# First output products in the turn of the last two heads, and a new deal of weight splits

## Chip, cores, metric

One Trainium2 chip; the program runs on eight NeuronCores at once, each with its own 256 of the 2048 rows and no traffic between cores. A time is device microseconds (us) of the slowest core. PE is TensorE, DVE VectorE, ACT ScalarE, POOL GpSimd, SP SyncE, which only issues DMAs.

## What is computed

Two post-norm layers: A (8 heads of low-rank latent attention) and B (16 heads in a sliding window, over one shared key and value projection).

```python
def _mla_mixer(x, ...):                      # layer A
    ...
    o = _mla_attention(q_nope, q_rope, k_nope, k_rope, v).reshape(B, S, A_WIDTH)
    return (o * jax.nn.silu(gate)) @ w_o

def _swa_sink_mixer(x, k_band, v_band, ...): # layer B
    ...
    p = e / (jnp.sum(e, axis=-1, keepdims=True) + jnp.exp(sink - m))
    o = jnp.einsum('bnhgqk,bnkhd->bnqhgd', p, v_band).reshape(B, S, B_WIDTH)
    return (o * jax.nn.silu(gate)) @ w_o

x = _layer_norm(DEEPNORM_ALPHA * x + y, ln_gain[layer], ln_bias[layer])
```

## The kernel before

Every float32 operand is kept as two parts, high (a rounding, written by ACT) and low (the rest, written by DVE). `product` (L74) is three matmuls, high by high, low by high and high by low. So each weight tile costs an ACT copy (`w_high`, or by halves `w_high_half`) and a DVE subtraction (`w_low`, `w_low_half`) before PE may use it. Weight tiles stand in a ring; `w_split` counts those whose low part is done, in order, and `w_ready(eng, m)` waits for tile m. Tiles 0 to 7 are layer A's output weights, one per head, 24 to 31 layer B's.

A core works on three row blocks (i = 0 to 2) of 128 rows, the last two its own. Each engine's program is one fixed list; engines meet only at semaphores. In layer A, PE, ACT and DVE all walk one list, `STEPS` (`attention_steps`). For head h and row block i: S is a 512-key tile of scores on PE (DVE takes its maximum), E its exponential on ACT, N the inverse of the sum on DVE, after which POOL scales the probabilities (`normalise`). T(h, kt) turns a 128-key tile by PE transposes; ACT copies the high part and DVE subtracts the low one, which frees its PSUM bank; three banks go round, so T number n waits for the low part of T number n-3. PV(h, kt) multiplies the turned tile with the values. O(h), on DVE, multiplies the head's sum with its gate. T and PV of head h run beside the scores of head h+1. After the last scores the list ends

```python
... T(6,15) PV(6,12) PV(6,13) PV(6,14) T(7,0) PV(6,15) T(7,1) T(7,2) O(6) T(7,3) PV(7,0) T(7,4) PV(7,1) ...
... T(7,15) PV(7,12) PV(7,13) PV(7,14) PV(7,15) O(7)
```

with nothing between the PVs of the last head but transposes. The same stretch carries "fill": ACT's list `HIGH_FILL` and DVE's `LOW_FILL` give, for each kt of PV(7, kt), one extra piece, `("w", m, half)` for half a weight tile or `("g", h)` for the split of head h's gated output (`gated_head_high`, `gated_head_low`; `g_split` counts them). What didn't fit follows the list: the gated outputs of heads 6 and 7, then tiles 3 to 7 (`EARLY` = 3).

`output_a(seq, k, n)` is one product of the output projection: head k, half n of the columns, one row block; `ORDER` takes block 1 first, in banks 0 and 1, which held score tiles. PE puts head 0's two products before PV(7,13) and PV(7,15) and does heads 1 to 7 after PV(7,15), each behind its `w_ready` and `g_split`. Then come the other row blocks, layer norms, transposes (`turn_rows`) and layer B's projections.

Layer B works on eight pairs of heads in a pipeline over n (L884 and on for PE): scores, a softmax on DVE, ACT and POOL, transposes (`swa_turn`, high and low parts `swa_turn_high`, `swa_turn_low`), values (`swa_values`), and the gated result: `values_low` on ACT, `gating` on DVE, `gated_high` on ACT, `gated_low` on DVE (the last three pairs; POOL does the earlier ones). The output products (`output_b`) of the pairs that are done are put between the steps. Weight tiles 28 to 31 are split around the last pairs: ACT by `TURNS`, DVE by `LOWS` and `HALVES`. ACT loads the table of its square root once, `preload_act_table_set` (L1261), at n = 10. On DVE n = 10 and 11 read

```python
n = 10: swa_turn_low(6) gating(5) gated_low(5) w_low(29) w_low(30) w_low(31)
n = 11: swa_turn_low(7) gating(6) gated_low(6)      then gating(7) gated_low(7)
```

Of the kernel before, what the change touches and what calls it, by code (L numbers as in the profile page):

```python
# [24 lines left out]
S = 2048  # L25
# [107 lines left out]
def build(nc, x_t, x_rows_in, w_kv_a, w_own, gains, key_turn_in, key_table_in, key_mask_in, query_mask_in, w_u, w_up, w_ring, w_kv,  # L133
# [151 lines left out]
    def w_ready(eng, m):  # L285

        eng.wait_ge(w_split, m + 1)

    HIGH_FILL = [(), ("w", 1, 0), ("w", 1, 1), ("g", 0), ("w", 2, 0), ("w", 2, 1), ("g", 1), ("g", 2), (), ("g", 3), ("g", 4), (),  # L290
                 ("g", 5)]
    LOW_FILL = [(), (), (), ("w", 1, 0), ("w", 1, 1), ("g", 0), ("w", 2, 0), ("w", 2, 1), ("g", 1), ("g", 2), (), ("g", 3),
                ("g", 4), (), ("g", 5)]
    EARLY = 3
    LATE = range(PAIRS - 3, PAIRS)

    tile_bank = lambda n: bank[(2, 3, 6, 7)[n] if n < 4 else 2 + n % 2]
# [23 lines left out]
    with nc.Block() as block:  # L321
# [237 lines left out]
        def _(pe):  # L559
# [85 lines left out]
            def output_a(seq, k, n):  # L645
                row, cols = slice(ORDER[seq] * P, (ORDER[seq] + 1) * P), slice(n * CH, (n + 1) * CH)
                return product(nc, bank[2 * (seq % 2) + n][:, :], g_hi[:, k, row], g_lo[:, k, row],
                               w_hi[slot(k)][:, cols], w_lo[slot(k)][:, cols], k == 0, k == KD - 1)

            for st in STEPS:  # L650
                if st in (("PV", HA - 1, KBS - 3), ("PV", HA - 1, KBS - 1)):
                    pe.wait_ge(exp_done, last_exp)
                    w_ready(pe, 0)
                    pe.wait_ge(g_split, 1)
                    output_a(0, 0, int(st[2] == KBS - 1))
                if st[0] == "QN" or st[0] == "QR":
                    out_ = claim(st)
                    if st == ("QR", 0):
# [104 lines left out]
            rows = lambda t: slice(t * P, (t + 1) * P)  # L763
            for seq, t in enumerate(ORDER):
                need(pe, half_added, 2 * (seq - 1))
                for k in range(int(seq == 0), KD):
                    w_ready(pe, k)
                    if seq == 0:
                        pe.wait_ge(g_split, k + 1)
                    for n in range(2):  # L770
                        last = output_a(seq, k, n)
                        if k == KD - 1:
                            last.then_inc(half_done, 1)
                    if seq == BLOCKS - 1 and k < KD - 1:
                        last.then_inc(w_used, 1)
                    if seq == BLOCKS - 1 and k == 5:
                        turn_rows(1, ORDER[1])
                if seq == 1:
                    turn_rows(0, ORDER[0])
# [141 lines left out]
        def _(act):  # L921
# [148 lines left out]

            def gated_head_high(h):
                act.wait_ge(gated_done, h + 1)
                act.wait_ge(score_done, last_exp)
                copy(g_hi[:, h, :], gate[:, h, :]).then_inc(g_hi_done, 1)

            for st in STEPS:
                if st in HIGH:
                    n = UNIT[st]
                    act.wait_ge(work_done, n + 1)  # L1080
                    b = work_bank(st)
                    if st[0] == "K":
                        copy(k_hi[:, st[2] * CH:(st[2] + 1) * CH], b[:, :]).then_inc(work_hi, 1)
                    elif st[0] == "QN":
                        copy(q_hi[:, st[1] % 2, :], b[:, 0:NQ]).then_inc(work_hi, 1)
                    elif st[0] == "V":
                        dst = v_hi[:, 2 * st[2]:2 * st[2] + 2, :].rearrange("p a n -> p (a n)")
                        copy(dst, b[:, :]).then_inc(work_hi, 1)
                    else:
                        _, h, kt = st  # L1090
                        i0 = max(0, kt - FIRST)
                        dst = last_hi[:, P:] if i0 == BLOCKS - 1 else pt_hi[kt % PT][:, i0 * P:]
                        copy(dst, b[:, i0 * P:NQ]).then_inc(work_hi, 1)
                elif st[0] == "RH":
                    h = st[1]
                    act.wait_ge(rq_sum, h // 2 + 1)
                    rotated = rot_q[h % 2 * ROPE:(h % 2 + 1) * ROPE, 1, :]
                    copy(qr_hh[0:ROPE, h % 4, :], rotated).then_inc(rq_hi, 1)
                    copy(qr_hh[ROPE:, h % 4, :], rotated).then_inc(rq_hi, 1)
                elif st[0] == "E":  # L1100
                    _, h, i, kb = st
                    b = block_no(h, i)
                    if kb == 0:
                        act.wait_ge(neg_done, b + 1)
                        need(act, sum_done, b - 1)
                    nc.scalar.activation(prob_of(b, kb * CH, kb * CH + width(i, kb)), bank[kb][:, 0:width(i, kb)], ACT.Exp,  # L1106
                                         bias=nmax[:, b % 2:b % 2 + 1], scale=SCALE,
                                         accum_out=sums[:, b % 2, kb:kb + 1]).then_inc(exp_done, 1)
                if st in (("V", 2, 6), ("V", 2, 7)):
                    w_high_half(0, st[2] - 6)  # L1110
                if st[0] == "PV" and st[1] == HA - 1 and st[2] < len(HIGH_FILL) and HIGH_FILL[st[2]]:
                    what, *of = HIGH_FILL[st[2]]
                    if what == "w":
                        w_high_half(*of)
                    else:
                        gated_head_high(*of)
                if st == ("E", 0, 1, NCH - 1):
                    act.wait_ge(line_made, 1)
                    nc.scalar.activation(line_sb[:, :], ps_of(0)[0:HB, 0:LINE], ACT.Copy, scale=-1.0).then_inc(line_copied, 1)
            for h in range(HA - 2, HA):  # L1120
                gated_head_high(h)
            for m in range(EARLY, KD):
                w_high(m)

            def root(row):
                act.wait_ge(mean_done, row + 1)
# [120 lines left out]
            for n in range(PAIRS + 4):  # L1247
                if 4 <= n < PAIRS + 4:
                    swa_turn_high(n - 4)
                if n >= 5:  # L1250
                    values_low(n - 5)
                if n - 5 in LATE:
                    gated_high(n - 5)
                if 1 <= n <= PAIRS:
                    query_high(n - 1)
                if 2 <= n < PAIRS + 2:
                    swa_softmax(n - 2)
                for m in TURNS.get(n, ()):
                    w_high(m)
                if n == PAIRS + 2:  # L1260
                    nc.scalar.preload_act_table_set("sqrt_and_others")  # L1261
            values_low(PAIRS - 1)
            gated_high(PAIRS - 1)

# [14 lines left out]
        def _(dve):  # L1279
# [134 lines left out]
            def gated_head_low(h):  # L1414
                dve.wait_ge(g_hi_done, h + 1)
                low(g_lo[:, h, :], gate[:, h, :], g_hi[:, h, :]).then_inc(g_split, 1)

            for st in STEPS:
# [49 lines left out]
                    tt(gate[:, h, :], ps_of(h)[:, 0:NQ], gate[:, h, :], ALU.mult).then_inc(gated_done, 1)  # L1469
                if st in (("V", 3, 6), ("V", 3, 7)):  # L1470
                    w_low_half(0, st[2] - 6)
                if st[0] == "PV" and st[1] == HA - 1 and st[2] < len(LOW_FILL) and LOW_FILL[st[2]]:
                    what, *of = LOW_FILL[st[2]]
                    if what == "w":
                        w_low_half(*of)
                    else:
                        gated_head_low(*of)
            for h in range(HA - 2, HA):
                gated_head_low(h)
            for m in range(EARLY, KD):  # L1480
                w_low(m)

            def add_half(row, t, x, bank0, n):
# [114 lines left out]
                low(gb_lo[:, n, :], gate_b[:, n, :], gb_hi[:, n, :]).then_inc(gb_split, 1)  # L1599

            LOWS = {1: (24,), 3: (25,), PAIRS + 1: (28,), PAIRS + 2: (29, 30, 31)}
            HALVES = {5: (26, 0), 6: (26, 1), 7: (27, 0), 8: (27, 1)}
            for n in range(PAIRS + 4):
                if 2 <= n < PAIRS + 2:
                    swa_minima(n - 2)
                if 1 <= n < 4:
                    query_low(n - 1)
                if 4 <= n < PAIRS + 4:
                    for b in range(2):  # L1610
                        swa_turn_low(n - 4, b)
                if n == PAIRS:
                    query_low(n - 1)
                if n >= 5:
                    gating(n - 5)
                if 2 <= n < PAIRS + 2:
                    for a in range(2):
                        swa_inverse(n - 2, a)
                if 4 <= n < PAIRS:
                    query_low(n - 1)  # L1620
                if n - 5 in LATE:
                    gated_low(n - 5)
                for m in LOWS.get(n, ()):
                    w_low(m)
                if n in HALVES:
                    w_low_half(*HALVES[n])
            gating(PAIRS - 1)
            gated_low(PAIRS - 1)
            dve.wait_ge(affine_b_in, 32)
# [132 lines left out]
```

## Time and profile before

| | us |
|---|---|
| three timed runs | 597.50, 597.52, 578.16 (median 597.50) |
| the profiled execution | 579.05 |
| its span on the slowest core, first to last instruction | 577.1 (the eight: 576.0 to 577.1) |
| PE, DVE, ACT, POOL busy in the span | 565.8, 392.5, 338.1, 167.0 |

All times inside the program are us from the start of this span, on the slowest core. Rows of a timeline give start, duration, engine, line, operation, output<-input, shape and count; a bracket is the idle time ahead and what ended it. Matmuls overlap: PE's real pace is the distance between two starts.

### The profile page before, as it was taken

To read this page: it belongs to the slowest core of one execution; us is meant where nothing else is said; L and a number is where in the kernel's file an instruction comes from. 1 tells how busy PE (TensorE), PEld (TensorE's weight loads), DVE (VectorE), ACT (ScalarE), POOL (GpSimd) and SP (SyncE) were. 2 spreads that over 40 slices of the span, in tenths; PEclk is the share of its full clock that TensorE was granted. 3 is DMA by queue.
4 is the path that set the end of the run, shared out by engine and by line. 5 is a ranking of instruction groups with operands and counts; after the bars stand their busy time and mean duration, and the time that the engine had idled before them with its cause. 6 is when DMAs were issued, how large, how long until landed. Compare 5 with 4: busy or idle time off the path is not lost.

```text
span 577.1 us, 9116 instructions; the slowest of 8 cores (576.0 to 577.1 us)
## 1 busy us (share of the span) xinstructions
PE 565.8 (98%) x3322; PEld 508.4 (88%) x3322; DVE 392.5 (68%) x758; ACT 338.1 (59%) x724; POOL 167.0 (29%) x220
## 2 busy tenths in 40 slices
PE   8999999999999999999999999999999999999994
PEld 6878899988898898998998988988887899999883
DVE  4888877155665755766656657557687598488986
ACT  5767667345564744635546647445684357699762
POOL 0002354221355331437212453311210000035630
PEclk9999999999999999999999999999999999999999
DMA  8959642000210200301101103007209497255002
GB/s 220 296 154 239 153 141 77 9 24 15 79 30 12 58 8 1 87 11 32 27 9 59 28 12 36 2 1 208 84 7 264 147 282 219 78 151 159 18 2 73
DMA packets 21418, 50.65 MB, mean 88 GB/s; under 512 B 2399, under 2 KB 8127, under 8 KB 21183
## 3 DMA queue, kind: packets, MB, share of 16 engines
q1 hardware_dynamic: 21231, 49.91, 31.7%
q8 instruction: 27, 0.44, 0.3%
q14 instruction: 16, 0.13, 0.1%
q10 hardware_dynamic: 144, 0.16, 0.1%
HBM read 45.87 MB, written 4.19 MB: 87 GB/s over the span
## 4 chain that ended last, share of the span: by engine, by line
PE 91%; DVE 4%; ACT 2%; DMA 1%; issue 1%; SPq 0%; DVEq 0%; ACTq 0%
PE bank L77 20%; PE bank L79 19%; PE bank L78 19%; PE bank L725 7%; PE bank L715 4%; PE bank L716 4%; PE bank L713 4%; PE bank L712 4%; PE bank L714 4%; DMA x_raw<-in_x_t 1%; PE bank L608 1%; PE bank L609 1%; PE bank L869 1%; DVE w_lo L1283 1%; PE bank L852 1%
## 5 line engine op out<-in xcount | busy, mean ns | idle before, releaser
L489 POOL TENSOR_SCALAR prob<-prob,rinv 128x512 f32<-128x512 f32 x88 | 56.9, 666 | 141.9 <-DVE rinv L1465 141.6
L1283 DVE TENSOR_TENSOR pt_lo<-bank,pt_hi 128x384 fp32r<-128x384 f32 (+1 forms) x120 | 64.9, 546 | 23.4 <-ACT pt_hi L922 20.9
L922 ACT ACTIVATE pt_hi<-bank 128x384 fp32r<-128x384 f32 (+1 forms) x120 | 57.4, 486 | 39.4 <-PE bank L725 38.6
L1449 DVE TENSOR_REDUCE mx<-bank 128x1 f32<-128x512 f32 x96 | 61.6, 653 | 26.3 <-PE bank L716 26.0
L1106 ACT ACTIVATE prob<-bank,nmax 128x512 f32<-128x512 f32 x88 | 57.8, 660 | 33.9 <-DVE nmax L1456 33.7
L725 PE MATMUL bank<-ident,prob 128*128 128x128 f32 x329 | 55.7, 273 | 0.4 <-DVE pt_lo L1283 0.3
L77 PE MATMUL bank<-pt_hi,v_hi 128*128 128x384 f32 (+1 forms) x120 | 48.9, 407 | 0.1
L725 PEld LDWEIGHTS bank<-ident,prob 128*128 128x128 f32 x329 | 41.0, 139 | 7.3 <-issue 2.9
L1283 DVE TENSOR_TENSOR w_lo<-w_raw,w_hi 128x1024 fp32r<-128x1024 f32 (+1 forms) x37 | 39.6, 1100 | 7.3 <-ACT w_hi L922 6.9
L922 ACT ACTIVATE k_hi<-bank 128x512 fp32r<-128x512 f32 x32 | 19.2, 602 | 39.9 <-PE bank L79 39.0
L79 PE MATMUL bank<-pt_hi,v_lo 128*128 128x384 f32 (+1 forms) x120 | 40.2, 335 | 0.0
L78 PE MATMUL bank<-pt_lo,v_hi 128*128 128x384 f32 (+1 forms) x120 | 39.9, 333 | 0.0
L712 PE MATMUL bank<-k_hi,q_hi 128*128 128x512 f32 x96 | 36.8, 383 | 0.0
L77 PE MATMUL bank<-xt_hi,w_hi 128*128 128x256 f32 x128 | 36.4, 284 | 0.0
L77 PE MATMUL bank<-up_hi,ckv_hi 128*128 128x256 f32 x128 | 36.3, 283 | 0.0
L79 PE MATMUL bank<-xt_hi,w_lo 128*128 128x256 f32 x128 | 36.2, 283 | 0.0
L716 PE MATMUL bank<-key_rot_mask,qr_lm 128*128 128x512 f32 x96 | 36.2, 377 | 0.0
L715 PE MATMUL bank<-key_rot,qr_hh 128*128 128x512 f32 x96 | 36.2, 377 | 0.0
L79 PE MATMUL bank<-up_hi,ckv_lo 128*128 128x256 f32 x128 | 36.2, 283 | 0.0
L78 PE MATMUL bank<-xt_lo,w_hi 128*128 128x256 f32 x128 | 36.2, 283 | 0.0
L713 PE MATMUL bank<-k_lo,q_hi 128*128 128x512 f32 x96 | 36.2, 377 | 0.0
L78 PE MATMUL bank<-up_lo,ckv_hi 128*128 128x256 f32 x128 | 36.2, 283 | 0.0
(237 smaller groups left out, 1658.9 us busy)
## 6 DMA issues: line engine op xcount, KB each, us to landing
w_raw<-in_w_ring SPq DMA_DIRECT2D x32, 512.0 KB, 5.3
x_raw<-in_x_t SPq DMA_DIRECT2D x32, 256.0 KB, 7.6
own_raw<-in_w_own SPq DMA_DIRECT2D x11, 512.0 KB, 4.3
bias_line<-line_sb SPq DMA_DIRECT2D x5, 576.0 KB
u_raw<-in_w_u SPq DMA_DIRECT2D x8, 320.0 KB, 3.7
bias<-bias_line SPq DMA_DIRECT2D x8, 256.0 KB, 3.6
up_raw<-in_w_up SPq DMA_DIRECT2D x4, 448.0 KB, 4.4
x_own<-in_x_rows SPq DMA_DIRECT2D x3, 512.0 KB, 11.4
```

The source lines that it names most:

```text
L77: nc.tensor.matmul(out, wh, ah, start=first, stop=False)
L78: nc.tensor.matmul(out, wh, al, start=False, stop=False)
L79: return nc.tensor.matmul(out, wl, ah, start=False, stop=last)
L712: nc.tensor.matmul(o, q_hi[:, s, rows], k_hi[:, keys], start=True, stop=False)
L713: nc.tensor.matmul(o, q_hi[:, s, rows], k_lo[:, keys], start=False, stop=False)
L715: nc.tensor.matmul(o, qr_hh[:, h % 4, rows], kr[:, keys], start=False, stop=False)
L716: nc.tensor.matmul(o, qr_lm[:, h % 4, rows], krm[:, keys], start=False, stop=True).then_inc(score_done, 1)
L725: last = nc.tensor.transpose(out_[:, i * P:(i + 1) * P], prob_of(block_no(h, i), kt * P, (kt + 1) * P), ident[:, :])
L922: copy = lambda out_, in_: nc.scalar.activation(out_, in_, ACT.Copy)
L1106: nc.scalar.activation(prob_of(b, kb * CH, kb * CH + width(i, kb)), bank[kb][:, 0:width(i, kb)], ACT.Exp, bias=nmax[:, b % 2:b % 2 + 1], s ...
L1283: return tt(dst, src, r(hi), ALU.subtract)
L1449: nc.vector.reduce_max(mx[:, block_no(h, i) % 2, kb:kb + 1], bank[kb][:, 0:width(i, kb)], AX.X).then_inc(max_done, 1)
```

## The change

Nothing is added to or taken from the computation; pieces are put elsewhere in the engines' lists.

- PE: head 0's two products go before PV(6,13) and T(7,3), and head 1's two take the places before PV(7,13) and PV(7,15). They wait for the exponentials of their own bank only.
- Head 0's gated split moves ahead: on ACT behind the exponential E(7,1,3), on DVE behind the maximum of S(7,2,1). Its fill places go to weight tile 3.
- Behind the last PV, DVE does tiles 4 and 5 before head 6's split, tile 6 before head 7's, then tile 7; ACT likewise.
- Band end: ACT's table load goes ahead of `gated_high(5)`; on DVE tiles 29 and 31 go by halves around `gated_low(5)` and `gating(6)`, and tile 30 stays whole.

```diff
+    HIGH_FILL = [(), ("w", 1, 0), ("w", 1, 1), ("w", 2, 0), ("w", 2, 1), ("g", 1), ("g", 2), (), ("g", 3), ("w", 3, 0), ("w", 3, 1),
+                 ("g", 4), ("g", 5)]
+    LOW_FILL = [(), (), (), ("w", 1, 0), ("w", 1, 1), ("w", 2, 0), ("w", 2, 1), ("g", 1), ("g", 2), (), ("g", 3), ("w", 3, 0),
+                (), ("w", 3, 1), ("g", 4), ("g", 5)]
+    OUT_FILL = {("PV", HA - 2, KBS - 3): (0, 0), ("T", HA - 1, 3): (0, 1),
+                ("PV", HA - 1, KBS - 3): (1, 0), ("PV", HA - 1, KBS - 1): (1, 1)}
...
             for st in STEPS:
-                if st in (("PV", HA - 1, KBS - 3), ("PV", HA - 1, KBS - 1)):
-                    pe.wait_ge(exp_done, last_exp)
-                    w_ready(pe, 0)
-                    pe.wait_ge(g_split, 1)
-                    output_a(0, 0, int(st[2] == KBS - 1))
+                if st in OUT_FILL:
+                    k, n = OUT_FILL[st]
+                    pe.wait_ge(exp_done, score_no(HA - 1, BLOCKS - 1, n) + 1)
+                    w_ready(pe, k)
+                    pe.wait_ge(g_split, k + 1)
+                    output_a(0, k, n)
...
-                for k in range(int(seq == 0), KD):
+                for k in range(2 if seq == 0 else 0, KD):
...
+                if st == ("E", HA - 1, 1, NCH - 1):
+                    gated_head_high(0)
...
+            gated_head_high(HA - 2)
+            w_high(4)
+            w_high(5)
+            gated_head_high(HA - 1)
+            w_high(6)
+            w_high(7)
...
+                if n == PAIRS + 2:
+                    nc.scalar.preload_act_table_set("sqrt_and_others")
                 if n - 5 in LATE:
                     gated_high(n - 5)
...
+                if st == ("S", HA - 1, BLOCKS - 1, 1):
+                    gated_head_low(0)
...
+            w_low(4)
+            w_low(5)
+            gated_head_low(HA - 2)
+            w_low(6)
+            gated_head_low(HA - 1)
+            w_low(7)
...
-            LOWS = {1: (24,), 3: (25,), PAIRS + 1: (28,), PAIRS + 2: (29, 30, 31)}
-            HALVES = {5: (26, 0), 6: (26, 1), 7: (27, 0), 8: (27, 1)}
+            LOWS = {1: (24,), 3: (25,), PAIRS + 1: (28,), PAIRS + 2: (30,)}
+            HALVES = {5: (26, 0), 6: (26, 1), 7: (27, 0), 8: (27, 1), PAIRS + 2: (29, 1)}
...
+                if n == PAIRS + 3:
+                    w_low_half(31, 0)
...
                 if n >= 5:
                     gating(n - 5)
+                if n == PAIRS + 2:
+                    w_low_half(29, 0)
+                if n == PAIRS + 3:
+                    w_low_half(31, 1)
```

## Rows read from the trace of the kernel before

**Rows 1.** Windows, core 3: us, PE busy (x count), granted clock, DMA share, GB/s.
```profile
434.10:444.70 10.60, 9.95 (x45) 1.00 0.99 258
444.70:540.00 95.30, 95.30 (x680) 1.00 0.56 167
```
**Rows 2.** Timeline of PE, 416 to 445 us.
```profile
416.70 0.33 PE L79 MATMUL bank<-pt_hi,v_lo 128*128 128x384 f32 x1
417.16 0.44 PE L77 MATMUL bank<-pt_hi,v_hi 128*128 128x384 f32 x1
...
418.43 0.32 PE L725 MATMUL bank<-ident,prob 128*128 128x128 f32 x1
...
420.23 0.30 PE L725 MATMUL bank<-ident,prob 128*128 128x128 f32 x1 [0.26 <-DVE pt_lo L1283]
...
434.10 0.40 PE L77 MATMUL bank<-w_hi,gated_hi 128*128 128x512 f32 x1
...
437.68 0.50 PE L77 MATMUL bank<-w_hi,gated_hi 128*128 128x512 f32 x1 [0.65 <-DVE w_lo L1283]
...
444.63 0.39 PE L77 MATMUL bank<-w_hi,gated_hi 128*128 128x512 f32 x1
```
**Rows 3.** Timeline of DVE, 409 to 442 us.
```profile
411.02 0.69 DVE L1449 TENSOR_REDUCE mx<-bank 128x1 f32<-128x512 f32 x1 [0.44 <-PE bank L716]
412.15 0.69 DVE L1449 TENSOR_REDUCE mx<-bank 128x1 f32<-128x512 f32 x1 [0.45 <-PE bank L716]
...
424.44 0.68 DVE L1283 TENSOR_TENSOR w_lo<-w_raw,w_hi 128x512 fp32r<-128x512 f32 x1
425.04 0.55 DVE L1283 TENSOR_TENSOR pt_lo<-bank,pt_hi 128x384 fp32r<-128x384 f32 x1
...
436.39 5.77 DVE L1283 TENSOR_TENSOR w_lo<-w_raw,w_hi 128x1024 fp32r<-128x1024 f32 x5 [0.39 <-ACT w_hi L922]
```
**Rows 4.** Timeline of POOL beside the last scores.
```profile
409.42 2.59 POOL L489 TENSOR_SCALAR prob_late<-prob_late,rinv 128x512 f32<-128x512 f32 x4 [4.69 <-DVE rinv L1465]
```
**Rows 5.** Timeline of ACT behind the last PV.
```profile
434.89 0.53 ACT L922 ACTIVATE gated_hi<-gate 128x384 fp32r<-128x384 f32 x1 [2.65 <-DVE gate L1469]
435.32 4.84 ACT L922 ACTIVATE w_hi<-w_raw 128x1024 fp32r<-128x1024 f32 x5
```
**Rows 6.** Line L383, 430 to 432 us: DMA issues of weight tiles 7 and 8.
```profile
L383 SPq DMA_DIRECT2D w_raw<-in_w_ring x2: 328/380/431, 431.1 to 431.5; - x2
...
DMA to landing us min/median/max: 5.1/5.6/6.2
```
**Rows 7.** Tile w_raw, 395 to 470 us: all its DMAs.
```profile
DMA to landing us min/median/max: 4.3/6.4/12.6
```
**Rows 8.** Timeline, DVE's end of the first layer norm and PE's transposes of it.
```profile
448.66 1.28 DVE L1508 SCALAR_TENSOR_TENSOR y_rows<-y_rows,rstd,affine_a 128x1024 f32<-128x1024 f32 x1
...
455.52 1.03 PE L760 MATMUL bank<-ident,y_rows 128*128 128x128 f32 x8
```
**Rows 9.** Timeline of DVE, band pairs.
```profile
543.85 1.20 DVE L1283 TENSOR_TENSOR w_lo<-w_raw,w_hi 128x512 fp32r<-128x512 f32 x1
...
554.10 3.49 DVE L1283 TENSOR_TENSOR w_lo<-w_raw,w_hi 128x1024 fp32r<-128x1024 f32 x3
557.57 1.29 DVE L1283 TENSOR_TENSOR ptb_lo<-bank,ptb_hi 128x512 fp32r<-128x512 f32 x2
```
**Rows 10.** Timeline of ACT, band end.
```profile
553.30 0.42 ACT L922 ACTIVATE gated_b_hi<-gate_b 128x256 fp32r<-128x256 f32 x1 [1.63 <-DVE gate_b L1595]
...
555.64 1.28 ACT L1261 ACT_TABLE_LOAD   x1
556.93 1.09 ACT L922 ACTIVATE ptb_hi<-bank 128x512 fp32r<-128x512 f32 x2
```
**Rows 11.** Timeline of PE, band end.
```profile
558.10 0.39 PE L79 MATMUL bank<-w_hi,gated_b_lo 128*128 128x512 f32 x1
558.91 0.50 PE L869 MATMUL bank<-ptb_hi,vs 128*128 128x512 f32 x1 [0.43 <-DVE ptb_lo L1283]
```

More of the change, by code:

```diff
@@ L287, in w_ready @@
         eng.wait_ge(w_split, m + 1)
[L290 to L294, printed above, removed]
+    HIGH_FILL = [(), ("w", 1, 0), ("w", 1, 1), ("w", 2, 0), ("w", 2, 1), ("g", 1), ("g", 2), (), ("g", 3), ("w", 3, 0), ("w", 3, 1),
[4 more added lines that the diff above has]
+                ("PV", HA - 1, KBS - 3): (1, 0), ("PV", HA - 1, KBS - 1): (1, 1)}
     LATE = range(PAIRS - 3, PAIRS)
@@ L1072, in gated_head_high @@
                 act.wait_ge(gated_done, h + 1)
-                act.wait_ge(score_done, last_exp)
+                act.wait_ge(score_done, last_exp if h > 0 else score_no(HA - 2, BLOCKS - 1, NCH - 1) + 1)
                 copy(g_hi[:, h, :], gate[:, h, :]).then_inc(g_hi_done, 1)
@@ L1119, in _ @@
                     nc.scalar.activation(line_sb[:, :], ps_of(0)[0:HB, 0:LINE], ACT.Copy, scale=-1.0).then_inc(line_copied, 1)
[L1120 to L1123, printed above, removed]
+            gated_head_high(HA - 2)
[4 more added lines that the diff above has]
+            w_high(7)
             def root(row):
@@ L1259, in _ @@
                     w_high(m)
-                if n == PAIRS + 2:
-                    nc.scalar.preload_act_table_set("sqrt_and_others")
             values_low(PAIRS - 1)
@@ L1477, in _ @@
                         gated_head_low(*of)
[L1478 to L1481, printed above, removed]
+            w_low(4)
[4 more added lines that the diff above has]
+            w_low(7)
             def add_half(row, t, x, bank0, n):
@@ L1622, in _ @@
                     gated_low(n - 5)
+                if n in HALVES:
+                    w_low_half(*HALVES[n])
                 for m in LOWS.get(n, ()):
                     w_low(m)
-                if n in HALVES:
-                    w_low_half(*HALVES[n])
             gating(PAIRS - 1)
```

## Prediction

> **What bounds the kernel.** I read the windows by stage first, then PE's timeline where PE is not full, then the engine that each bracket names. From 444.70 to 540 PE has work in all 95.30 us, at a granted clock of 1.00 [rows 1]: there only PE's own instructions count, and the change moves none of them, so what PE gains before 444 reaches the end of the span. In 434.10 to 444.70 PE is busy 9.95 of 10.60 us [rows 1]. So the most that can be had is the sum of PE's few idle pieces, some 3 us of 577, and I price them one by one.
>
> PE's pace, the distance between starts, is the unit. From 437.68 to 444.63 PE runs ten products [rows 2]: 0.69 us each, 0.23 per 512-column matmul, so by columns 0.17 for 384 and 0.12 for 256. PV(6,13) is then 0.52, PV(6,14) 0.35. A matmul's shown duration overlaps the next start by some 0.15, so a bracket [0.26] or [0.65] stands for a lost pace of 0.41 or 0.80.
>
> *The turn.* The matmul at 416.70 ends PV(6,12); PE is free at 416.87, PV(6,13) starts at 417.16 and T(7,0) at 418.43 [rows 2]. Of these 1.56 us the two PVs need 0.87, and 0.69 are idle. T(7,0) can't be earlier, since it waits for a chain (last maximum, exponentials, sum, POOL's scaling). T(7,3), at 420.23, loses 0.41 to a low part [rows 2].
>
> *Behind the last PV.* Heads 1 and 2 run from 434.10, then head 3 waits 0.80 for tile 3's low part, the first of five on DVE, 1.15 each [rows 2, 3].
>
> *Band end.* The matmul at 558.10 leaves PE free at 558.33; the last pair's values start at 558.91, behind a low part of its turned probabilities [rows 11], which DVE does at 557.57, after three whole weight tiles (554.10, 3.49) [rows 9]: 0.58 lost.
>
> **The change part by part.** *Product (0,0) before PV(6,13).* It takes PE from 416.87 to 417.56; PV(6,13), ready at 417.16, and PV(6,14) follow until 418.43, when T(7,0) is ready. Cost 0. Below: nothing is gained here. Above: 0.69, if PE's order and not the chain sets T(7,0).
>
> *Product (0,1) before T(7,3).* 0.69, of which 0.41 fills the wait: +0.28 (bounds 0.28 and 0.69; lower needs a later T(7,3) anyway).
>
> *Head 0's split, early.* ACT is free for it after E(7,1,3). On DVE it stands between two maxima, where DVE idles 0.44, up to 411.02; the next idles 0.45, up to 412.15 [rows 3]. At 0.55, as a low part of this shape takes [rows 3], it delays nothing that isn't caught up: the maximum at 411.02 starts 0.1 late and ends before 412.15. But POOL scales probabilities from 409.42 for 2.59 [rows 4], and a half weight tile beside POOL's work took 1.20 [rows 9] against 0.68 [rows 3], 0.52 more. With 0.55 + 0.52 from 410.58 (411.02 less 0.44) it ends at 411.65, the maximum behind it, 0.65 on, at 412.30: the last maximum, and the whole chain to T(7,0), is 0.15 late. Bounds 0 and 0.5 (a stretch of twice 0.52, less what is caught up). I take +0.15, the row with the same two kinds of operands.
>
> The Trainium skill (SBUF — State Buffer, "Who interferes with whom") says that a VectorE instruction with two SBUF inputs and a GpSimd instruction that reads SBUF shut each other out for a whole instruction. By it the split would wait for one of POOL's four (0.65 each [rows 4]): 410.58 + 0.65 + 0.55 + 0.65 = 412.43, 0.28 late in place of 0.15, and the sum 0.13 smaller.
>
> *Fill.* Between T(7,6) and T(7,11) DVE had four half tiles and one gated split, and has the same after. The new halves of tile 3 come at PV(7,11) and PV(7,13), where DVE has nothing that PE needs soon; half a tile costs 0.60 of DVE (424.44 to 425.04 [rows 3]). DVE is full here, so the turn moves with T(7,3): 0.28 + 0.15 = 0.43 late, with no room to catch up. The places before PV(7,13) and PV(7,15) hold two products before and after: 0. If this cover fails (each half at its full 0.68, each low part at 0.55 and not 0.47), ten pieces make it 0.8 later.
>
> *Behind the last PV.* Start at 434.10 + 0.43 = 434.53. Twelve products, not fourteen, of 0.69: until 442.81 against 444.63, **1.8 gained**, if nothing waits. ACT: O(7) is done where `gated_high` of head 7 began, 434.89 [rows 5], now 435.3; tiles 4 and 5 (0.97 each) fit into the 2.65 idle ahead of it [rows 5], tiles 6 and 7 are done by 437.8. DVE from 435.2 with 1.15 a tile and 0.47 a split: tile 4 at 436.4 (PE wants it at 437.3), tile 5 at 437.6 (438.7), tile 6 at 439.2 (440.1), tile 7 at 440.8 (441.4). The smallest room is 0.6. Tile 7's DMA is issued behind T(7,15), at 431.1, with 5.1 to 6.2 to its landing [rows 6]: 437.7 at the latest, and ACT wants it at 436.8. Even 0.9 late it costs 0.3 or less.
>
> SP waits for the eighth `g_split`, now some 4 us later; behind it stand masks, layer B's affine rows and tile 9, none wanted before 460. The first layer norm waits for DMAs issued behind the last PV, and may not start earlier; it ended at 449.94, and PE turns its rows at 455.52 [rows 8], now 453.7: 3.8 of room. So the 1.8 stays.
>
> *Band end.* The table load (1.28 [rows 10]) moves into 1.63 of ACT's idle time ahead of 553.30 [rows 10]; `swa_turn_high(7)`, at 556.93 behind the load [rows 10], comes at 555.65. On DVE one whole tile and two halves remain ahead of `swa_turn_low(7)`, not three tiles: 553.3 + 0.6 + 0.35 + 0.6 + 1.15 = 556.0, held by ACT until 556.2, done at 557.45 instead of 558.8. PE wants it at 558.33: the wait of 0.58 goes. What is late next is the gated result of pairs 6 and 7, each half a tile of 31 later than it could be but ahead of PE by 0.2 or more. If the first half of tile 29 takes 1.20 beside POOL, `swa_turn_low` ends at 557.8, still in time, and pair 7 lags by 0.15. Bounds 0 and 0.75; I take **0.6**.
>
> Sum: 579.05 - 1.8 - 0.6 = 576.65, called **576.6**. The profiled execution's 579.05 agrees with the lowest run shown, 578.16, and lies 3.1% under the median of 597.50; the sum stands against the former, and its difference, 0.4%, is the same for the latter.
>
> **The rivals.** *DVE becomes the bound of the turn*: the 0.8 above. DVE's rows show it nearly without a pause there, which speaks for it; the distances between its rows, 0.60 and 0.47, are measured in that very stretch, against. 576.6 + 0.8 = 577.4.
>
> *The table load doesn't fit*: its idle place, 551.67 to 553.30, is 1.63 wide, so ACT may be held 0.35 longer than 1.28 before `gated_high(5)` is late. Held twice the shown 1.28 it would end at 554.23, and everything behind it is 0.9 later: `swa_turn_low(7)` ends at 558.35, the splits of pairs 6 and 7 are late by 0.5 and 0.15, and the band end gives nothing: 577.2. Against: before the change the next instruction starts at 556.93, 0.01 behind the load [rows 10].
>
> The Trainium skill (ScalarE: Activation LUTs, "What ACT_TABLE_LOAD costs") gives a switch 1283 ns and a drain of some 1380 ns more, by which the band's gain would go in just this way; the trace agrees with the first and shows no second.
>
> *The early products aren't covered*, the change not doing what it says: both cost 0.69 in place. 0.69 + 0.41 given back: 577.7.
>
> *Slower: tile 7 isn't there.* PE now wants it at 441.4, 2 us sooner, while its load starts no earlier and the DMA engines are at 0.99 [rows 1]; the slowest landing of a tile was 12.6 [rows 7]. Landed at 431.5 + 12.6 = 444.1, then 0.97, 1.2 and 0.1, PE starts head 7 at 446.4 and ends 1.4 later, 3.2 behind 444.63; less the band's 0.6 that is 581.7. It costs from a landing 6.5 us behind the issue on, and makes the kernel slower from 10 us. Against: tile 7 took 5.1 to 6.2, ahead of the loads that crowd the engines.
>
> **How the numbers follow.** Forecast 0.62; DVE the bound 0.14; table load 0.09; products not covered 0.10; tile 7 late 0.05. The forecast's low end has the turn at 1.95, the band at 0.75 and a run as far under 579.05 as 578.16 is: 575.4, rounded to 575.2. The high end takes in the three milder rivals with 577.7 and the same spread of 0.9: 578.6. Left out are the late tile and a little noise at each end. A measurement of this kernel can tell about 2%, 11.6 us; no case reaches that far, so within 2% gets 0.97, faster 0.01 for idle time that I don't see, slower 0.02, for a tile later still.
>
> **What would show it.** Right: PE without a bracket between 416.9 and 420.5 and behind the last PV, seq 0's last product ended near 442.8, the last pair's values started without a wait, PE's busy total unchanged at 565.8 within 1 us, the span near 574.7. Wrong: a bracket from w_lo before head 7 (tile or DVE late), the last maximum of head 7 later than 412.5 (POOL), T(7,14) waiting over 0.3 (DVE), `gated_high(5)` later than its input by over 0.1 (the table). The whole would be wrong if PE shows new idle time between 444 and 540, or a granted clock under 1.00 there.

## Result and profile after

The profiled execution of the changed kernel took 576.2 us, its span is 574.1 (the eight cores 572.6 to 574.1). Eleven runs of each kernel were timed on the first chip. The ratio is 0.9958, interval 0.9943 to 0.9972: 0.42% faster, 2.4 us of 579. It compares only the runs with the clock up on all cores, four of before and six of the change, since a kernel takes some 20 us more where a core's TensorE clock is granted at 0.81 in the first 174 us (594.8 us on core 0 of turn_only, below, 573.6 on its core 4); the medians of all eleven, 597.52 and 576.22, are not compared.

The windows of the changed kernel, core 7, behind the last PV and on. The columns are the window and its length, the busy time (and count) of PE, PE's weight loads, DVE, ACT and POOL, then as in [rows 1] the granted clock, the DMA share and GB/s:

```profile
434.28:442.47 8.19, 8.19 (x39) 6.76 (x37) 6.21 (x8) 3.77 (x5) 0.00 (x0) 1.00 0.98 224
442.47:538.00 95.53, 95.53 (x681) 90.78 (x680) 73.27 (x149) 65.33 (x132) 19.00 (x38) 1.00 0.61 175
```

PE has no idle left in the first stretch, which had 0.65 of it in [rows 1]; the second is full as before. PE's timeline, same core:

```profile
411.66 0.39 PE L718 MATMUL bank<-key_rot_mask,qr_lm 128*128 128x512 f32 x1
...
416.64 0.35 PE L79 MATMUL bank<-pt_hi,v_lo 128*128 128x384 f32 x1
416.82 0.40 PE L77 MATMUL bank<-w_hi,gated_hi 128*128 128x512 f32 x1
...
417.51 0.34 PE L77 MATMUL bank<-pt_hi,v_hi 128*128 128x384 f32 x1
...
418.39 0.29 PE L727 MATMUL bank<-ident,prob 128*128 128x128 f32 x1
...
419.68 0.48 PE L77 MATMUL bank<-w_hi,gated_hi 128*128 128x512 f32 x1
...
420.46 0.27 PE L727 MATMUL bank<-ident,prob 128*128 128x128 f32 x1
...
434.16 0.28 PE L79 MATMUL bank<-last_hi,v_lo 128*128 128x256 f32 x1
434.28 0.40 PE L77 MATMUL bank<-w_hi,gated_hi 128*128 128x512 f32 x1
...
442.24 0.39 PE L79 MATMUL bank<-w_hi,gated_lo 128*128 128x512 f32 x1
442.47 0.39 PE L77 MATMUL bank<-w_hi,gated_hi 128*128 128x512 f32 x1
...
551.60 1.08 PE L854 MATMUL bank<-ident,prob_b 128*128 128x128 f32 x8
...
556.17 0.39 PE L871 MATMUL bank<-ptb_hi,vs 128*128 128x512 f32 x1
...
566.60 0.39 PE L79 MATMUL bank<-w_hi,gated_b_lo 128*128 128x512 f32 x1
```

To be read against [rows 2, 11]: product (0,0) stands at 416.82, and T(7,0) still comes at 418.39 (418.43 before). Product (0,1) stands at 419.68, and T(7,3) starts at 420.46 without its bracket (420.23 before). The products behind the last PV run without one until 442.47 (444.63 before), and the last pair's values, at 556.17, follow without the [0.43].

DVE, around the last scores, behind the last PV and at the first layer norm, then at the band end; POOL's four scalings beside the last scores; ACT at the band end:

```profile
409.18 1.33 DVE L1455 TENSOR_REDUCE mx<-bank 128x1 f32<-128x512 f32 x2
410.43 0.70 DVE L1289 TENSOR_TENSOR gated_lo<-gate,gated_hi 128x384 fp32r<-128x384 f32 x1
411.05 0.68 DVE L1455 TENSOR_REDUCE mx<-bank 128x1 f32<-128x512 f32 x1
412.09 0.69 DVE L1455 TENSOR_REDUCE mx<-bank 128x1 f32<-128x512 f32 x1 [0.36 <-PE bank L718]
...
434.95 2.35 DVE L1289 TENSOR_TENSOR w_lo<-w_raw,w_hi 128x1024 fp32r<-128x1024 f32 x2
...
439.29 1.22 DVE L1289 TENSOR_TENSOR w_lo<-w_raw,w_hi 128x1024 fp32r<-128x1024 f32 x1
446.03 0.69 DVE L1497 SCALAR_TENSOR_TENSOR y_rows<-x_own,bank 128x512 f32<-128x512 f32 x1 [5.52 <-DMA affine_a<-in_ln_bias]
...
450.44 1.28 DVE L1518 SCALAR_TENSOR_TENSOR y_rows<-y_rows,rstd,affine_a 128x1024 f32<-128x1024 f32 x1
...
552.16 1.81 DVE L1289 TENSOR_TENSOR w_lo<-w_raw,w_hi 128x512 fp32r<-128x512 f32 x2
554.11 1.29 DVE L1289 TENSOR_TENSOR ptb_lo<-bank,ptb_hi 128x512 fp32r<-128x512 f32 x2
```
```profile
409.36 2.88 POOL L490 TENSOR_SCALAR prob_late<-prob_late,rinv 128x512 f32<-128x512 f32 x4 [4.72 <-DVE rinv L1471]
```
```profile
549.53 1.28 ACT L1259 ACT_TABLE_LOAD   x1
551.13 0.42 ACT L924 ACTIVATE gated_b_hi<-gate_b 128x256 fp32r<-128x256 f32 x1 [0.32 <-DVE gate_b L1605]
```

The same first layer norm in the kernel before, on DVE:

```profile
444.26 0.69 DVE L1487 SCALAR_TENSOR_TENSOR y_rows<-x_own,bank 128x512 f32<-128x512 f32 x1 [2.09 <-PE bank L79]
```

Head 0's split takes 0.70 beside POOL (0.55 alone, in [rows 3]), and POOL's four 2.88 for 2.59 [rows 4]; the maximum behind it still waits 0.36 for PE. The table load ends 0.32 before `gated_high(5)` has its input: it fits. The first layer norm starts at 446.03, 1.77 later than before: its wait now ends with the affine rows' DMA and not with PE. It ends at 451.72, and PE turns its rows at 453.35, so 1.63 of room is left.

### The profile page after: what moved, and what is told of

Its sections match the earlier page's. It is cut to its first block, busy times and chain, and to the rows that moved or that the text cites. A ratio compares the mean times of both kernels' runs of the same rounds, so it can differ in the third digit from the quotient of the medians.

```text
span 574.1 us, 9123 instructions; the slowest of 8 cores (572.6 to 574.1 us)
## 1 busy us (share of the span) xinstructions
PE 564.4 (98%) x3322; PEld 508.4 (89%) x3322; DVE 392.5 (68%) x761; ACT 337.9 (59%) x725; POOL 167.8 (29%) x220
## 4 chain that ended last, share of the span: by engine, by line
PE 95%; DMA 2%; SPq 1%; DVE 1%; ACT 1%; issue 0%; DVEq 0%
PE bank L77 21%; PE bank L79 21%; PE bank L78 21%; PE bank L727 7%; PE bank L717 4%; PE bank L718 4%; PE bank L714 4%; PE bank L716 4%; PE bank L715 4%; DMA x_raw<-in_x_t 2%; PE bank L871 1%; PE bank L854 1%; PE bank L610 1%; PE bank L609 1%; PE bank L839 1%; PE bank L840 1%
## 5 line engine op out<-in xcount | busy, mean ns | idle before, releaser
L716 PE MATMUL bank<-k_hi,q_lo 128*128 128x512 f32 x96 | 36.2, 377 | 0.0
```

The source lines that it names most:

```text
L716: nc.tensor.matmul(o, q_lo[:, s, rows], k_hi[:, keys], start=False, stop=False)
```

## Experiments

Three distances on PE are exact enough to tell tenths apart: from the start of the last score matmul (411.66 above) to that of the last PV matmul (434.16), to that of the last matmul of the first block's 16 products (442.24), and from the last transposes of the band (551.60) to the last matmul (566.60). The table gives their medians over the cores whose granted clock was 1.00 behind 174 us; single cores differ by at most 0.08.

| kernel | to last PV | to 16th product | band end |
|---|---|---|---|
| before | 22.24 | 32.65 | 15.68 |
| the change | 22.50 | 30.58 | 15.00 |
| turn_only | 22.51 | 30.59 | 15.68 |
| band_only | 22.24 | 32.65 | 14.99 |
| no_first | 22.51 | 31.27 | 14.98 |
| both_early | 22.92 | 31.01 | 14.99 |
| no_early | 22.26 | 31.69 | 14.98 |
| gap_back | 22.51 | 31.77 | 15.00 |
| old_tail | 22.50 | 31.57 | 14.99 |
| table_back | 22.51 | 30.59 | 16.30 |
| deal_back | 22.50 | 30.57 | 15.62 |

By it the turn gives 2.07, the band end 0.68, together 2.75; the two timed comparisons of the change give 2.4 (above) and 2.8 (after_again, below).

**One half of the change alone** (turn_only has the band end of before, band_only has the turn of before):

> Only the turn and the stretch behind the last PV are changed; the band end is as before. My theory, with the profile of the changed kernel: row block 1's last product ends near 442.5 as in the changed kernel (2.1 before 444.63), and the wait of 0.58 ahead of the last pair's values is back, so the span is 0.6 to 0.7 longer than the changed kernel's and about 2.1 to 2.3 shorter than before: ratio to before near 0.9962. Rival (the gain of the turn is lost between 444 and 540, and the change lives on the band end): span within 0.5 of before.

> Only the band end is changed; the turn is as before. Theory: the wait ahead of the last pair's values goes, PE ends 0.67 earlier, ratio to before near 0.9988, which an interval of some 0.0015 on either side will hardly tell from 1; the profile shows it in PE's timeline from 536 on. Rival (the band end brings the larger part): 1.5 us or more.

In the table each half does its own part and nothing of the other's. band_only timed at 0.9991 (0.9980 to 1.0002), 0.5 us against an expected 0.67, which the timing alone can't tell from no change. turn_only timed at 1.0229 (1.0209 to 1.0250): on this second chip it is slower, 612.08 to 598.47, though PE's distance is 2.06 shorter. On the two of its cores whose clock was never lowered the span was 573.6 and 573.9; on four others it was 609.0 to 609.8, at a mean granted clock of 0.90. That is the subject of the last group.

**The band end: table load and deal apart.** table_back leaves the deal and puts the table load back, deal_back the reverse (it takes `LOWS = {..., PAIRS + 2: (29, 30, 31)}` and no halves of 29 and 31):

```diff
-                if n == PAIRS + 2:
-                    nc.scalar.preload_act_table_set("sqrt_and_others")
                 if n - 5 in LATE:
                     gated_high(n - 5)
...
                 for m in TURNS.get(n, ()):
                     w_high(m)
+                if n == PAIRS + 2:
+                    nc.scalar.preload_act_table_set("sqrt_and_others")
```

> Only the table load goes back behind tiles 30 and 31. Theory (load and deal are needed together): the high parts of the last pair come 1.28 later, DVE's low parts end 0.4 to 0.5 behind PE's want, and the splits of the last two pairs lag as well: PE ends 0.6 to 0.9 later than in the changed kernel, counted from the start of the scores of the last pair. Rival (DVE's new deal alone brings the gain): less than 0.2 later.

> Only DVE's deal of tiles 29 to 31 goes back, the table load stays early. Theory: three whole tiles stand ahead of the last pair's low parts again, which end some 0.45 behind PE's want; PE ends 0.5 to 0.6 later than in the changed kernel, counted from the same start. Rival (the table load alone brings the gain): less than 0.2 later.

Timelines of table_back, core 3: ACT, then DVE, then PE.

```profile
554.64 1.28 ACT L1267 ACT_TABLE_LOAD   x1
555.94 1.09 ACT L924 ACTIVATE ptb_hi<-bank 128x512 fp32r<-128x512 f32 x2
```
```profile
556.57 1.29 DVE L1289 TENSOR_TENSOR ptb_lo<-bank,ptb_hi 128x512 fp32r<-128x512 f32 x2 [1.42 <-ACT ptb_hi L924]
```
```profile
557.91 0.50 PE L871 MATMUL bank<-ptb_hi,vs 128*128 128x512 f32 x1 [0.38 <-DVE ptb_lo L1289]
...
560.78 0.47 PE L77 MATMUL bank<-w_hi,gated_b_hi 128*128 128x512 f32 x1 [0.26 <-DVE gated_b_lo L1289]
```

With the deal alone DVE is free 1.42 us early and waits for ACT's high part, which stands behind the load; the half tiles of 31, left for later, then stand behind the turned probabilities and make the next gated result late too (the second bracket), and the band end is 0.62 longer than before (16.30). With the load alone ACT is early and DVE's three whole tiles keep it late: 15.62, a gain of 0.06. Only both together give 0.68. So both engines ended this wait at nearly the same time, and table_back's 1.30 against the change is more than the 0.6 to 0.9 expected, where the lag of the splits, which makes the second wait, was priced too low. The rival that the load is free anyway falls.

**The early products.** no_first leaves out (0,0)'s place, both_early puts (0,1) behind PV(6,13), no_early has neither:

```diff
# no_first
-    OUT_FILL = {("PV", HA - 2, KBS - 3): (0, 0), ("T", HA - 1, 3): (0, 1),
-                ("PV", HA - 1, KBS - 3): (1, 0), ("PV", HA - 1, KBS - 1): (1, 1)}
+    OUT_FILL = {("T", HA - 1, 3): (0, 0),
+                ("PV", HA - 1, KBS - 3): (0, 1), ("PV", HA - 1, KBS - 1): (1, 0)}
# both_early
+    OUT_FILL = {("PV", HA - 2, KBS - 3): (0, 0), ("PV", HA - 2, KBS - 2): (0, 1), ...
# no_early
+    OUT_FILL = {("PV", HA - 1, KBS - 3): (0, 0), ("PV", HA - 1, KBS - 1): (0, 1)}
```

> Product (0,0) is not put before PV(6,13) but before T(7,3); (0,1) and (1,0) take the two places in the last head, (1,1) comes behind. Theory (the place before PV(6,13) costs nothing, since a chain holds T(7,0)): T(7,0) starts at the same 418.4, and row block 1's last product ends 0.69 later than in the changed kernel, at 443.2. Rival (a product costs 0.69 wherever it stands): T(7,0) starts 0.69 earlier and the end stays at 442.5.

> Product (0,1) goes before PV(6,14) in place of T(7,3), so both stand ahead of T(7,0). Theory: the idle time ahead of T(7,0) is used up by the first, so T(7,0) is 0.69 later (419.1), the wait at T(7,3) of 0.41 is back behind it, and row block 1's last product ends 0.4 to 0.5 later than in the changed kernel, near 442.9. Rival (T(7,3) waits for something that doesn't hang on T(7,0)): T(7,3) at 420.3 to 420.5 as now and no loss.

> The changed kernel without its two early products: (0,0) and (0,1) stand where they stood before, ahead of PV(7,13) and PV(7,15), and head 1's go behind the last PV; the weight splits stay as the change deals them, so tile 3 is there and PE is full behind the last PV. Time, by my theory that each early product fills idle of PE: the wait before T(7,3) is back, the last PV ends 22.25 us behind the last score matmul and not 22.50, fourteen products of 0.68 follow without a wait, the 16th starts at 31.7 in place of 30.58; 1.1 us longer than the change, some 1.7 less than before. Rival, that the early products gain nothing: 30.6. Clock: if the closed idle behind the last PV by itself brings the second lowered stretch, it is here too on a chip that lowers the clock in the first 174 us; if the early products bring it, it is not.

Without (0,0) the last PV ends at the same 22.51 and the 16th product 0.69 later, one product: its cost in place is nothing. Without (0,1) as well, T(7,3) waits again, the last PV is 0.25 earlier, and the 16th product another 0.42 later: (0,1) costs 0.27 of its 0.69. With both in the first gap PE's timeline of both_early, core 6, reads

```profile
436.01 0.40 PE L77 MATMUL bank<-w_hi,gated_hi 128*128 128x512 f32 x1
...
437.24 0.40 PE L77 MATMUL bank<-w_hi,gated_hi 128*128 128x512 f32 x1
...
440.05 0.30 PE L727 MATMUL bank<-ident,prob 128*128 128x128 f32 x1 [0.25 <-DVE pt_lo L1289]
```

and T(7,0) starts 7.43 us behind the last score matmul, against 6.70 to 6.74 in before, the change, no_first and no_early: the second product has no gap to fill, and T(7,3)'s wait is back. So the first gap holds just one product, and in all the others not PE but the chain of head 7 sets T(7,0): in the change, POOL's four last scalings begin at 417.61, so that the first (a quarter of 2.69) ends near 418.28, just ahead of 418.39.

```profile
417.61 2.69 POOL L490 TENSOR_SCALAR prob_late<-prob_late,rinv 128x512 f32<-128x512 f32 x4 [5.36 <-DVE rinv L1471]
```

**Behind the last PV.** gap_back takes tile 3 out of the fill, so that it is whole and late again, behind head 6's split; old_tail keeps tile 3 and puts only the order back; tile7_late moves the DMAs of tiles 7 and 8:

```diff
# gap_back (ACT's list and order likewise)
-                 ... ("g", 3), ("w", 3, 0), (), ("w", 3, 1), ("g", 4), ("g", 5)]
+                 ... ("g", 3), (), (), (), ("g", 4), ("g", 5)]
# old_tail (ACT likewise)
-            w_low(4)
-            w_low(5)
             gated_head_low(HA - 2)
-            w_low(6)
             gated_head_low(HA - 1)
-            w_low(7)
+            for m in range(4, KD):
+                w_low(m)
# tile7_late
-            for m in range(KD - 1, WR - 1):
-                load_w(m)
             sp.wait_ge(pv_done, all_pv)
... x_own[0], affine_a ...
+                    for m in range(KD - 1, WR - 1):
+                        load_w(m)
```

> The changed kernel with tile 3's split dealt back behind the last PV, so PE idles there again (0.9 to 1.0 us by my count: tile 3's low part is ready at 436.6 where PE wants it at 435.65). By PE's rows alone it is 0.9 to 1.0 slower than the changed kernel on cores with the clock up. Theory A: no core has the second fall of the clock, so on a chip where the changed kernel has it, this kernel is the faster one by over 10 us. Theory B: no difference but the 1.0.

> The change with only the order behind the last PV put back: both last gated splits first, then tiles 4 to 7, on ScalarE and on VectorE; tiles 4 and 5 are then not split on ScalarE while it waits for the last gate. Theory: tile 4's high part comes behind gated_high of head 7, 2.7 us later than now, its low part ends some 0.7 us behind the place where PE wants it, and PE waits before head 4: the 16th product of the first sequence starts 31.2 to 31.35 us behind the last score matmul, against 30.58 in the change; span some 0.7 longer. Rival, that the order is free because tile 3's two halves already went ahead: 30.58, no wait.

> The change with weight tiles 7 and 8 of layer A loaded behind the first own rows and the first affine rows instead of behind T(7,15). This tries the formula of the slower rival: a late tile 7 costs its landing, plus 0.97 for the high part, 1.2 for the low part and 0.1, against the place where PE wants it. In the changed kernel the affine rows, issued in the same place, landed 8 to 11 us behind their issue. So tile 7, issued some 4.3 us later than now, should land some 8.5 to 12 us behind its issue, and PE should start head 7's products 2.3 us behind the landing, 5 to 8.7 us later than in the changed kernel; all of it reaches the end of the span, since PE is full behind: span 579 to 582. The other theory, that the engines have room here and the tile lands in 4 to 6 us: head 7 starts 1.5 to 2 us late and the span is 575 to 576.

gap_back timed at 0.9982 (0.9964 to 0.9999) on a third chip, whose clock was up in all of its nine runs, so that its theories A and B can't be told apart there. PE's waits in gap_back (core 3) and in old_tail's second run (core 0):

```profile
436.85 0.50 PE L77 MATMUL bank<-w_hi,gated_hi 128*128 128x512 f32 x1 [0.87 <-DVE w_lo L1289]
```
```profile
457.92 0.50 PE L77 MATMUL bank<-w_hi,gated_hi 128*128 128x512 f32 x1 [0.65 <-DVE w_lo L1287]
```

A bracket of 0.87 costs 1.19 to the 16th product, one of 0.65 costs 0.99. Both edits' waits are where they were expected, gap_back's 0.2 to 0.3 dearer and old_tail's 0.2 to 0.4. In tile7_late, ACT and PE of core 0:

```profile
464.71 1.06 ACT L924 ACTIVATE w_hi<-w_raw 128x1024 fp32r<-128x1024 f32 x1 [8.69 <-DMA w_raw<-in_w_ring]
...
467.08 0.79 PE L77 MATMUL bank<-w_hi,gated_hi 128*128 128x512 f32 x1 [6.17 <-DVE w_lo L1289]
```

Issued at 455.31, the tile landed 9.4 us later, and PE started 2.37 behind the landing: the slower rival's formula (2.27) holds, PE's wait was 5.0 to 7.3 on the eight cores, and what kept it away in the change is the tile's early issue, with 3.7 to 4.4 us to its landing ([rows 6]: 5.1 to 6.2). The span itself, 617, says nothing of the formula: the clock was granted at 0.50 in 464 to 468 us and at 0.81 from 475 to 500 (core 0).

**The clock.** after_again and after_third are the changed kernel on the third and a fourth chip, gap_second is gap_back on the fourth, old_tail_timed is old_tail on a fifth, with no_early.

> The changed kernel itself, beside the kernel before on one chip. In the runs of the parts, the granted clock of the kernel before fell in one stretch only (from 10 us), while the three kernels that hold the change of the turn had a second fall on some cores, 6 to 7 us behind the last PV, to the end. Theory A (PE's idle 0.80 us behind the last PV was what kept the clock up there, and the change closes it): on a chip where the kernel before shows the one stretch, the changed kernel shows the second fall, some 14 to 16 us on the cores that have it. Theory B (an accident of those runs): cores of this kernel lie where those of the kernel before lie, less 2.4 to 3.0 us, and no core falls behind 440.

> The changed kernel once more, beside the next one, for the second lowered stretch of TensorE's clock. Theory that the closed idle of PE behind the last PV brings it: where this chip lowers the clock in the first 174 us on a core, some cores show a second stretch at 0.81 from about 460 us on, here and not in the kernel before. Where the chip lowers it nowhere, nothing is told: ratio 0.995, PE's distance from the last score matmul to the 16th product 30.58.

> The changed kernel with tile 3 whole again behind the last PV, so that PE idles there as before. Theory that the closed idle brings the second lowered stretch: no such stretch here, on a chip that shows it in the changed kernel. Rival, that something else in the turn brings it (the two early products): the stretch from about 460 us on is there too. In time: PE's wait costs 1.2 us (31.77 in place of 30.58 to the 16th product), ratio 0.998 where the clock is not lowered.

> The change with the old order behind the last PV once more, timed: PE waits 0.65 us before head 4, where the change has no wait. If that idle is enough to keep the second lowered stretch away, ratio to before some 0.997 on every chip (1.8 us less), also where the change itself comes to 1.02; if it was chance, 1.02 there.

On the third chip, where 10 to 174 us had a granted clock of 1.00, the change timed at 0.9951 (0.9935 to 0.9966), and its trace can tell nothing of the two theories. On the fourth, 1.0224 (1.0209 to 1.0240). Windows of core 3 there, after_third:

```profile
10.00:174.00 164.00, 164.00 (x748) 147.66 (x748) 95.36 (x149) 88.60 (x160) 38.66 (x32) 0.81 0.39 107
174.00:453.80 279.80, 279.66 (x1685) 252.16 (x1684) 183.29 (x382) 156.03 (x380) 98.22 (x125) 1.00 0.17 41
453.80:458.00 4.20, 4.20 (x21) 3.46 (x20) 4.16 (x6) 3.43 (x5) 0.00 (x0) 1.00 0.89 318
...
464.00:500.00 36.00, 36.00 (x184) 31.86 (x183) 27.18 (x35) 14.32 (x22) 0.00 (x0) 0.81 0.69 209
```

and gap_second, same chip and core:

```profile
10.00:174.00 164.00, 164.00 (x748) 147.47 (x748) 95.86 (x149) 89.07 (x162) 38.62 (x32) 0.81 0.38 106
174.00:453.80 279.80, 279.66 (x1684) 252.15 (x1683) 182.46 (x380) 155.15 (x378) 98.16 (x125) 1.00 0.17 41
453.80:458.00 4.20, 3.34 (x16) 2.47 (x15) 3.85 (x5) 3.46 (x5) 0.00 (x0) 1.00 1.03 262
...
464.00:500.00 36.00, 36.00 (x221) 32.21 (x219) 28.13 (x35) 16.67 (x26) 0.00 (x0) 1.00 0.78 249
```

Until the last PV (453.8) the two are alike. Behind it PE is idle for 0.86 of 4.20 us in gap_second and not at all in after_third; after 460 us the one keeps the full 2.4 GHz, the other is granted 0.81 of it, between its levels of 1.2 and 2.4, and does 184 matmuls in 36 us for 221. no_early, without the early products but with PE full behind the last PV, has the lowered stretch too, on four cores at 610.6 to 611.0 us, and takes 613.30 us. old_tail_timed, with an idle of 0.65 and both early products, has none on the same chip. The windows of no_early, core 1, and of old_tail_timed, core 0:

```profile
453.70:457.90 4.20, 4.20 (x22) 3.48 (x21) 4.17 (x6) 3.45 (x5) 0.00 (x0) 1.00 0.98 293
464.00:500.00 36.00, 36.00 (x180) 31.64 (x179) 25.92 (x34) 13.58 (x20) 0.00 (x0) 0.81 0.66 201
```
```profile
453.80:458.00 4.20, 3.55 (x18) 2.65 (x16) 3.65 (x7) 2.87 (x4) 0.00 (x0) 1.00 0.94 330
464.00:500.00 36.00, 36.00 (x220) 32.18 (x219) 28.14 (x35) 16.47 (x25) 0.00 (x0) 1.00 0.86 255
```

So on these chips the stretch goes with the closed idle, not with the products; by what means so short an idle keeps it away is not shown. A core with both lowered stretches has a mean clock of 0.90 and takes 609 us or more. Counted by that over the second, fourth and fifth chip, such a core stood in 25 of 25 runs of kernels with PE full there (turn_only, no_first, both_early, after_third, no_early) and in 2 of 78 of those with 0.65 to 0.86 us of idle (before, band_only, gap_second, both runs of old_tail). Another 5 of the 78 had cores at 0.81 to 0.88, lower still, and no trace of them tells in which stretches.

Three things limit the rule. More idle is not safer: tile7_late, with 5.0 to 7.3 us of it, had cores near 0.90 in all three runs. The lowered end can also come later and on a core whose clock was up in the first 174 us, as in deal_back, which has PE full behind the last PV, on the third chip. Its core 6 reads

```profile
10.00:174.00 164.00, 163.45 (x871) 146.68 (x870) 110.18 (x178) 99.26 (x186) 50.06 (x44) 1.00 0.42 115
440.00:480.00 40.00, 40.00 (x243) 35.67 (x242) 29.04 (x37) 17.61 (x28) 0.00 (x0) 1.00 0.83 242
490.00:560.00 70.00, 70.00 (x467) 67.32 (x467) 52.53 (x142) 54.16 (x124) 28.94 (x55) 0.81 0.32 84
```

And on the first and third chip 5 of 20 runs with PE full there (one of eleven of the change, one of five of after_again, all three of deal_back) took 607 to 652 us and none of 32 with the idle more than 599. Of these five only deal_back's 607.03 has a trace, so where the clock fell in the others is not known.

Timed against before, old_tail_timed is at 0.9971 (0.9959 to 0.9982) on the fifth chip and gap_second at 0.9972 (0.9961 to 0.9983) on the fourth, where the change comes to 1.022. Both thus beat before on chips that lower the clock; by PE's rows old_tail is 1.8 us shorter than before anywhere and 1.0 longer than the change.

## Why the prediction was right, and where it was not

*The time.* 576.6 was forecast for an execution of 579.05, a ratio of 0.9958; measured were 0.9958 and 576.2. That the ratios agree to the last digit is luck: both parts came out larger than forecast (below), 2.75 by PE's distances where 2.4 were summed, and the timed ratio is known to 0.8 us only. Two steps failed. The first is the one from the sum to a verdict: "A measurement of this kernel can tell about 2%, 11.6 us", which gave 0.97 to a time within 2%. The interval of the timed ratio is 0.15% to either side, 0.8 us, and the 2.4 us forecast are three times that. A gain summed from waits that each have a row, with 0.62 of the chance, had to be called a small gain and not no change. The second is the clock, a term that the sum put at nothing (below).

*The turn*, forecast 1.8, is 2.07. Product (0,0) at nothing: right. Product (0,1) at 0.28: 0.27. Head 0's split at 0.15: nothing, since beside POOL it took 0.15 more than its 0.55 and not 0.52, and DVE had 0.36 of idle left; POOL's four scalings took 0.29 more. That is the mis-sized term; the rest is the pace of a product, 0.683 (8.19 for twelve) where 0.69 was read. The rival that DVE becomes the bound, 0.8, falls: the last PV came 0.26 later (22.50 for 22.24), which is (0,1)'s cost alone. The Trainium skill (SBUF — State Buffer, "Who interferes with whom") has one of DVE and POOL shut out for a whole instruction; here DVE's split is 0.15 longer and four POOL instructions together 0.29, less than one of either. The wait behind the last PV was put at 0.80 and is 0.96 (no_early against before); the sum took it out with the rows' own 10.53 and doesn't suffer from it. A bracket was taken to stand for 0.15 more than it shows. That holds at T(7,3); behind the last PV it is 0.3 more, here, in old_tail and in gap_back. So part of a lost pace is shown as busy time, and PE's busy total, forecast as unchanged within 1 us, fell: 563.9 to 565.1 on the eight cores, for 565.7 to 566.3 before.

*The band end*, forecast 0.6, is 0.68; the bracket of 0.43 again stood for more than 0.58. The table load fits, by 0.32. Of the drain in the Trainium skill (ScalarE: Activation LUTs, "What ACT_TABLE_LOAD costs") this run shows nothing either.

*What is late next.* The room at the first layer norm was put at 3.8 and is 1.63: the second of its affine rows' DMAs landed 10.7 us behind its issue at 435.32 and not 8.9 as before, after PE's products were done. It cost nothing, but 1.6 us more from the turn would have met it.

*The clock.* The range of 575.2 to 578.6 holds for the clock up on all cores alone: the prediction saw the base of its sum 3.1% under the median of 597.50 and gave this difference no term. That "a granted clock under 1.00" shows behind 444 stood among the signs that would make the whole wrong. It did not appear in the changed kernel's profile on the first and third chip, and it did on the second (by turn_only) and the fourth, where core 3 took 610.3 us against 594.6 in gap_second, which waits 1.2 us more: 16.9 lost against a gain of 2.75. No rival of mine had it, and a slower kernel had 0.02 of the chance: I read the 1.00 of [rows 1] from one execution as a constant.

## What to carry to other kernels

A PE bracket costs more than it shows: compare the distances between matmuls around it, with and without. Where two engines end a wait within a few tenths of each other, an edit to one of them gives nothing and can cost; look for the pair. And idle time of PE is not always waste: before closing the last of it in a long dense stretch, look at the granted clock in runs on several chips.

## What was not expected of the hardware

So does why the wait before T(7,3) in both_early and no_early, [0.25], 14 us ahead of the last PV, did not keep it away as the one behind the last PV did.
